# A decoder layer in float32 halves on eight cores: zeros dropped behind half tiles, first weights in places of their own, key blocks added in two pairs

## The chip, the cores and the metric

One Trainium2 chip, all 8 cores. Each core computes 128 of the 1024 tokens' output rows, and no core waits for another. The time of a run is that of the slowest core, in device microseconds. Runs before: median 303.26 us of 3 (303.13 to 303.33).

## What is computed

A hybrid decoder layer on x (1024 tokens x 1024 channels, float32). One projection gives all of the following; two attention mixers are merged by sigmoid gates, and a squared-ReLU MLP follows:

```
q_a, kc, vc, ks, vs, kw, vw, g_a, q_b, k_b, v_b, gate_a, gate_b = jnp.split(u @ w_in, split_offsets(), axis=-1)
k_cmp = compress_blocks(kc[:, idx], pos_k, w1k, w2k)      # blocks of 32 keys, plus pos, through an MLP
v_cmp = compress_blocks(vc[:, idx], pos_v, w1v, w2v)
merged = jax.nn.sigmoid(gate_a) * y_a + jax.nn.sigmoid(gate_b) * y_b
h = layer_norm(alpha * h + merged @ w_out, ln1_g, ln1_b)
ff = jnp.square(jax.nn.relu(h @ w_up)) @ w_down
h = layer_norm(alpha * h + ff, ln2_g, ln2_b)
```

## The kernel before, in words

Each core holds all of x, turned (channels on the partitions), as eight tiles k = 0 to 7 of 128 channels x 1024 tokens; its own 128 tokens are the last (OWN on). Every float32 operand is split in two float32r parts: ScalarE copies the high part (`w_hi`, `xh`), VectorE subtracts it for the low part (`w_lo` over the raw weights, `xl` over the raw x), and TensorE multiplies high by high, high by low and low by high, three matmuls each (`product`, L1271 to L1276).

Weights come in **units** (`UNITS`, L85): kv0 to kv3 (two tiles of 256 columns each: keys and values to be compressed), kb (keys of the second mixer), q0 to q3, v0 and v1, the compression weights, and so on to the MLP. A unit's raw weights go to a place of `RAW_RING`, its high part to one of `HI_RING`. `ring` gives each unit the place that is longest free. `load_unit` (L607) is SyncE's: if the place held a unit before, it waits until TensorE is done with that one (`unit_done`). The first five places, of 8 KB on each partition, take kv0 to kv3 and kb, so q0 waits for kv0, q1 for kv1, and v0 for kb. All loads go through SyncE's one queue, in the order of L627 to L632.

The order on each engine is written out by hand up to the attention. x's first tile comes in two halves (`X_PARTS`, L63), so there are nine parts. ScalarE (L763 to L769) and VectorE (L1014 to L1030) go part by part, with a kv unit ahead of every second tile, then kb, q0 to q3. VectorE's `blocks(0)` (L996) stands between q1 and q2: it waits for kv3's products and adds the position embedding to the keys' blocks in four operations of 64 partitions x 1008 (a pair for each of two groups). Then come q2, q3, v0, the low parts of kb's keys (`keys_low`, L970) and v1.

TensorE (L1302 to L1329) first multiplies zeros (`stay_warm`, L1298: 11 matmuls into an idle bank), then takes the parts as they come: six matmuls for each half tile, each followed by six more of zeros, then twelve for each whole tile; then kb, q0 to q3, and the turned values from v0 and v1 (L1351), ahead of which it waits for `blocks(0)`.

GpSimd (L653) issues four small loads at the start (positions, the compression's second weights, sinks, the query's token), makes the identity and the edge columns, and, when all of `xl` is ready, copies the core's own tokens together (`xoh`, `xol`, L672 and L673). Gate units behind ks are loaded once these copies are made.

Of the kernel before, what the change touches and what calls it, by code (L numbers as in the profile page):

```python
# [21 lines left out]
F32 = mybir.dt.float32  # L22
# [5 lines left out]
P = 128  # L28
# [73 lines left out]
WINDOW_KEYS_AT, TURNS_AT = 147, 77  # L102
RAW_RING = ([(3 + 8 * i, 0, LAST) for i in range(5)] + [(67, INPUT_READ + 6, LAST), (WINDOW_KEYS_AT, U["out0"], LAST)]
            + [(107, U["out1"], LAST), (115, U["out2"], LAST), (QUERIES_AT, U["out3"], LAST)]
            + [(TURNS_AT + 16 * i, U["up3"], LAST) for i in range(2)] + [(177, U["up3"], LAST)])
HI_RING = ([(43 + 8 * i, 0, LAST, 0) for i in range(3)] + [(169 + 8 * i, 0, U["q3"], 0) for i in range(2)]
# [177 lines left out]
def layer(nc, x_t, x_own, key_token, query_token, weights, cmp_w2, cmp_pos, sinks, ln, out):  # L284
# [36 lines left out]

    w_raw = [raw_slot(f"w_raw{i}", at) for i, (at, _, _) in enumerate(RAW_RING)]
    w_lo = [raw_slot(f"w_lo{i}", at, F32R) for i, (at, _, _) in enumerate(RAW_RING)]
    w_hi = [sb(f"w_hi{i}", at, [P, UNIT], F32R) for i, (at, _, _, _) in enumerate(HI_RING)]

# [280 lines left out]
    def _(sp):  # L606
        def load_unit(n):  # L607
            if RAW_BEFORE[n] is not None:

                sp.wait_ge(unit_done, RAW_BEFORE[n] + 1)  # L610
            elif RAW_RING[RAW_SLOT[n]][0] == WINDOW_KEYS_AT:
                sp.wait_ge(scores_done, len(PARTS))
            elif RAW_RING[RAW_SLOT[n]][0] == QUERIES_AT:
                sp.wait_ge(scores_done, len(PARTS))
            elif RAW_RING[RAW_SLOT[n]][0] in (107, 115):
                sp.wait_ge(probs_turned, ATT[5]["block0"])
            elif n >= LATE:
                sp.wait_ge(values_done, BLOCKS)
            elif n > INPUT_READ:

                sp.wait_ge(unit_done, INPUT_READ + 1)
                sp.wait_ge(own_copied, 2)
            source = weights[n].rearrange("p t (h c) -> p (t h) c", c=HALF) if n >= U["up0"] else weights[n]
            sp.dma_start(unit(w_raw, RAW_SLOT, n), source).then_inc(w_loaded[RAW_SLOT[n]], 16)


        for part, (k, cols) in enumerate(X_PARTS):  # L627
            if part == 0 or (k % 2 == 0 and k > 0):
                load_unit(U["kv0"] + k // 2)
# [24 lines left out]
    def _(pool):  # L654
        pool.dma_start(pos_t[:, :, :], cmp_pos).then_inc(pos_in, 16)
        pool.dma_start(w2[:, :, :], cmp_w2).then_inc(w2_in, 16)
        pool.dma_start(sink_row[:, :], sinks.partition_broadcast(P)).then_inc(sinks_in, 16)
        pool.dma_start(query[:, :], query_token).then_inc(query_in, 16)
        pool.memset(ident[:, :], 0.0).then_inc(ident_step, 1)
# [10 lines left out]

        pool.wait_ge(xl_ready, len(X_PARTS))
        pool.tensor_copy(xoh[:, :, :], xh[:, :, OWN:SEQ]).then_inc(own_copied, 1)  # L672
        pool.tensor_copy(xol[:, :, :], xl[:, :, OWN:SEQ]).then_inc(own_copied, 1)  # L673


# [41 lines left out]
    def _(act):  # L717
# [5 lines left out]
        def split_half(n, half):  # L723
            act.wait_ge(w_loaded[RAW_SLOT[n]], 16 * (RAW_USE[n] + 1))
            done_before = HI_RING[HI_SLOT[n]][3]
# [36 lines left out]

        for part, (k, cols) in enumerate(X_PARTS):  # L763
            if part == 0 or (k % 2 == 0 and k > 0):
                split(U["kv0"] + k // 2)
            act.wait_ge(x_loaded[part], 16)
            act.activation(xh[:, k, cols], x_raw[:, k, cols], ACT.Copy).then_inc(xh_ready, 1)  # L767
        for name in ("kb", "q0", "q1", "q2", "q3"):
            split(U[name])  # L769
# [188 lines left out]
    def _(dve):  # L958
# [311 lines left out]
    def _(pe):  # L1270
# [31 lines left out]
        pe.wait_ge(idle_ready, 1)  # L1302
        stay_warm(11)


        for part, (k, cols) in enumerate(X_PARTS):
            n, t = U["kv0"] + k // 2, k % 2
            edges = [slice(c, c + HALF) for c in range(cols.start, cols.stop, HALF)]
            for kind, bank in enumerate((KC_BANK, VC_BANK)):
# [3 lines left out]
                for hi_w, hi_x in ((True, True), (False, True), (True, False)):  # L1313
# [479 lines left out]
```

## Time and profile before

| | us |
|---|---|
| median of 3 runs | 303.26 |
| profiled execution | 302.99 |
| its span on the slowest core (7) | 301.2 |
| spans of the cores 0 to 7 | 299.6, 298.4, 298.0, 300.3, 298.3, 299.9, 297.8, 301.2 |
| TensorE matmul busy, of the span | 286.7 (95%) |
| VectorE busy | 254.8 (85%) |
| ScalarE busy | 215.1 (71%) |
| GpSimd busy | 45.6 (15%) |
| share of the chain that ended last: TensorE | 78% |
| the same: VectorE | 13% |
| the same: DMA | 4% |

The span runs from a core's first to its last instruction; the profiled execution's own time is 1.8 us more. The page is that of core 7. Times in views by core count from that core's own start. "L1275" is a line of the kernel; where a helper issues an instruction, the line is the helper's.

### The profile page before, as it was taken

The numbers are of one execution on the slowest core, as the hardware profiler recorded it, in microseconds if no ns is written. First come the engines' busy times: TensorE is split into PE (matmuls) and PEld (weight loads), VectorE is DVE, ScalarE is ACT, GpSimd is POOL, SyncE is SP. The second block draws the span as 40 slices with busy tenths as digits, with TensorE's granted clock in tenths as the row PEclk, the third lists the DMA queues.
The fourth block names the chain that finished last, engine by engine and source line by source line (L and its number), as shares of the span: only waits on it lengthen the run. The fifth ranks groups of instructions, "written<-read, shape, count | busy, mean of one in ns | idle before, by whom it ended". The sixth has DMA issues, their size and how long they took to land.

```text
span 301.2 us, 4162 instructions; the slowest of 8 cores (297.8 to 301.2 us)
## 1 busy us (share of the span) xinstructions
PE 286.7 (95%) x1478; PEld 236.5 (79%) x1478; DVE 254.8 (85%) x377; ACT 215.1 (71%) x333; POOL 45.6 (15%) x55
## 2 busy tenths in 40 slices
PE   8879999999999999899999999989999999999990
PEld 3458889999998887688888776757788888888880
DVE  2378999997986789999996999899989889889495
ACT  3376559556679598979799993818968879879520
POOL 4003000054011410893353000000000000000000
PEclk9979999999999999999999999999999999999997
DMA  6998489325783078403746999999999999999001
GB/s 192 263 336 283 153 320 317 134 70 196 223 282 139 0 257 302 143 0 141 261 157 222 293 330 339 343 344 346 345 338 307 322 338 344 348 329 347 2 2 70
DMA packets 14949, 71.37 MB, mean 237 GB/s; under 512 B 1424, under 2 KB 1696, under 8 KB 8528
## 3 DMA queue, kind: packets, MB, share of 16 engines
q1 hardware_dynamic: 14480, 70.23, 68.9%
q0 software_dynamic: 304, 0.74, 1.1%
q8 instruction: 12, 0.20, 0.3%
q10 hardware_dynamic: 144, 0.13, 0.1%
q14 instruction: 9, 0.07, 0.1%
HBM read 70.57 MB, written 0.52 MB: 236 GB/s over the span
## 4 chain that ended last, share of the span: by engine, by line
PE 78%; DVE 13%; DMA 4%; ACT 1%; issue 1%; SPq 1%; POOL 1%; DVEq 0%
PE ps L1275 44%; PE ps L1689 13%; PE ps L1323 6%; DVE w_lo L967 4%; DMA x_raw<-x_t 4%; PE ps L1476 3%; PE ps L1463 3%; PE ps L1448 2%; PE ps L1589 2%; DVE pt_lo L1110 2%; DVE p_wc L1094 2%; PE ps L1670 1%; DVE k_slc L975 1%; PE ps L1439 1%; ACT k_slc L738 1%
## 5 line engine op out<-in xcount | busy, mean ns | idle before, releaser
L967 DVE TENSOR_TENSOR w_lo<-w_raw,w_hi 128x1024 fp32r<-128x1024 f32 (+3 forms) x126 | 138.3, 1143 | 12.4 <-ACT w_hi L731 11.7
L731 ACT ACTIVATE w_hi<-w_raw 128x1024 fp32r<-128x1024 f32 (+3 forms) x126 | 117.2, 984 | 14.1 <-DMA w_raw<-w_q 8.0
L1275 PE MATMUL ps<-w_hi,turned_hi 128*128 128x512 f32 (+1 forms) x68 | 26.5, 390 | 0.0
L1275 PE MATMUL ps<-w_hi,turned_lo 128*128 128x512 f32 (+1 forms) x68 | 25.7, 379 | 0.0
L1275 PE MATMUL ps<-w_lo,turned_hi 128*128 128x512 f32 (+1 forms) x68 | 25.7, 377 | 0.0
L1110 DVE TENSOR_TENSOR pt_lo<-ps,pt_hi 128x512 fp32r<-128x512 f32 (+1 forms) x32 | 21.2, 685 | 2.8 <-ACT pt_hi L831 2.6
L831 ACT ACTIVATE pt_hi<-ps 128x512 fp32r<-128x512 f32 (+1 forms) x32 | 18.1, 595 | 1.9 <-PE ps L1463 1.7
L1275 PE MATMUL ps<-w_hi,xh 128*128 128x256 f32 (+3 forms) x56 | 18.6, 333 | 0.0
L1275 PE MATMUL ps<-w_hi,xl 128*128 128x256 f32 (+3 forms) x56 | 18.5, 331 | 0.0
L1275 PE MATMUL ps<-w_lo,xh 128*128 128x256 f32 (+3 forms) x56 | 18.5, 330 | 0.0
L1689 PE MATMUL ps<-w_hi,u_hi 128*128 128x512 f32 x56 | 17.5, 393 | 0.6 <-DVE u_lo L1245 0.6
L1018 DVE TENSOR_TENSOR xl<-x_raw,xh 128x1024 fp32r<-128x1024 f32 (+1 forms) x9 | 10.0, 1107 | 9.2 <-ACT xh L767 9.1
L1689 PE MATMUL ps<-w_lo,u_hi 128*128 128x512 f32 x56 | 17.3, 390 | 0.0
L1689 PE MATMUL ps<-w_hi,u_lo 128*128 128x512 f32 x56 | 17.2, 389 | 0.0
L708 POOL TENSOR_SCALAR p_wc<-p_wc,row_s,gate 128x640 f32<-128x640 f32 (+1 forms) x16 | 15.8, 1001 | 6.1 <-DVE row_s L1105 6.1
L767 ACT ACTIVATE xh<-x_raw 128x1024 fp32r<-128x1024 f32 (+1 forms) x9 | 8.7, 965 | 9.1 <-DMA x_raw<-x_t 9.0
L1275 PE MATMUL ps<-xh,w_hi 128*128 128x320 f32 (+3 forms) x48 | 14.9, 336 | 0.0
L1275 PE MATMUL ps<-xh,w_lo 128*128 128x320 f32 (+3 forms) x48 | 14.8, 336 | 0.0
L1275 PE MATMUL ps<-xl,w_hi 128*128 128x320 f32 (+3 forms) x48 | 14.8, 336 | 0.0
L1275 PEld LDWEIGHTS ps<-w_hi,turned_lo 128*128 128x128 f32 x68 | 12.8, 188 | 2.5
L1275 PEld LDWEIGHTS ps<-w_lo,turned_hi 128*128 128x128 f32 x68 | 12.8, 189 | 2.2
L1275 PEld LDWEIGHTS ps<-w_hi,turned_hi 128*128 128x128 f32 x68 | 12.8, 188 | 2.2
(207 smaller groups left out, 665.6 us busy)
## 6 DMA issues: line engine op xcount, KB each, us to landing
w_raw<-w_up SPq DMA_DIRECT2D x16, 1024.0 KB, 20.0
w_raw<-w_down SPq DMA_DIRECT2D x16, 1024.0 KB, 21.3
w_raw<-w_gate SPq DMA_DIRECT2D x8, 1024.0 KB, 7.3
w_raw<-w_q SPq DMA_DIRECT2D x4, 1024.0 KB, 6.2
w_raw<-w_cmp_w SPq DMA_DIRECT2D x4, 1024.0 KB, 7.2
w_raw<-w_branch SPq DMA_DIRECT2D x4, 1024.0 KB, 5.4
w_raw<-w_out SPq DMA_DIRECT2D x4, 1024.0 KB, 13.8
x_raw<-x_t SPq DMA_DIRECT2D x7, 512.0 KB, 13.5
```

The costliest lines, as they stand in the source:

```text
L708: pool.tensor_scalar(row, row, row_s[:, c:c + 1], 1.0 if what == "swa" else gate[:, column:column + 1], ALU.mult, ALU.mult).then_inc(probs ...
L731: act.activation(hi_of(n)[:, tiles], unit(w_raw, RAW_SLOT, n)[:, tiles], ACT.Copy).then_inc(w_hi_ready, 1)
L767: act.activation(xh[:, k, cols], x_raw[:, k, cols], ACT.Copy).then_inc(xh_ready, 1)
L831: act.activation(pt_hi[t % PT_RING][0:rows, :, :], ps[0:rows, T_BANKS[t % 2], :].rearrange("p (r q) -> p r q", r=R), ACT.Copy).then_inc(pt ...
L967: dve.tensor_tensor(lo_of(n)[:, tiles], unit(w_raw, RAW_SLOT, n)[:, tiles], hi_of(n)[:, tiles], ALU.subtract).then_inc(w_lo_ready, 1)
L1018: dve.tensor_tensor(xl[:, k, cols], x_raw[:, k, cols], xh[:, k, cols], ALU.subtract).then_inc(xl_ready, 1)
L1110: dve.tensor_tensor(pt_lo[t % PT_RING][0:rows, :, :], ps[0:rows, T_BANKS[t % 2], :].rearrange("p (r q) -> p r q", r=R), pt_hi[t % PT_RING] ...
L1275: done = pe.matmul(to, stat, moving[columns], start=first and n == 0, stop=last and n == 2)
L1323: done = pe.matmul(to, (hi_of if hi_w else lo_of)(n)[:, t, columns], (xh if hi_x else xl)[:, k, c], start=k == 0 and hi_w and hi_x, stop=k ...
L1463: done = pe.transpose(ps[0:rows, T_BANKS[t % 2], r * P:(r + 1) * P], probs(u)[:, r, at:at + rows], ident[:, :])
L1476: done = pe.matmul(ps[:, OUT_BANK, :], value_block(u, i)[0:rows], pt[t % PT_RING][0:rows, :, :].rearrange("p r q -> p (r q)"), start=first ...
L1689: done = pe.matmul(ps[:, SUM_BANK[half], :], stat[:, f, :], down_columns(part, n, t, cols), start=j == 0 and f == 0 and i == 0, stop=half ...
```

## The change

What it does:

- TensorE: the two groups of six zero matmuls behind the half tiles go; the first group is 10 in place of 11.
- Places: kv0 to kv3 and kb get small places of their own (147 to 155 KB and up), used once. q0 to q3 and v0 take the five large places first, and their loads wait for nothing.
- kv0 is loaded tile by tile: its first tile ahead of x's first half, its second behind x's first tile; ScalarE and VectorE split it likewise.
- GpSimd: its four small loads come behind the identity and the edges, when the high part of k = 2 is made (`xh_ready` of 4). The copies of the own tokens move from GpSimd to ScalarE, behind kb and ahead of q0.
- VectorE: the keys' additions are issued in two pairs, one ahead of q2 and one behind it.

`HALVED` only writes the same nine parts in another way.

```diff
-X_PARTS = [(0, slice(0, HALF)), (0, slice(HALF, SEQ))] + [(k, slice(0, SEQ)) for k in range(1, KT)]
+HALVED = 1
+X_PARTS = ([(k, slice(half * HALF, (half + 1) * HALF)) for k in range(HALVED) for half in range(2)]
+           + [(k, slice(0, SEQ)) for k in range(HALVED, KT)])
...
+LOADED_FIRST = U["q0"] + 5
...
-RAW_RING = ([(3 + 8 * i, 0, LAST) for i in range(5)] + [(67, INPUT_READ + 6, LAST), (WINDOW_KEYS_AT, U["out0"], LAST)]
+FIRST_AT = {147 + 2 * i: 2 * P * 2 for i in range(KT // 2)} | {155: KT * P}
+RAW_RING = ([(3 + 8 * i, U["q0"], LAST) for i in range(5)] + [(67, INPUT_READ + 6, LAST), (WINDOW_KEYS_AT, U["out0"], LAST)]
...
+            + [(at, n, n) for n, at in enumerate(FIRST_AT)])
...
             if RAW_BEFORE[n] is not None:
                 sp.wait_ge(unit_done, RAW_BEFORE[n] + 1)
+            elif n < LOADED_FIRST:
+                pass
...
         for part, (k, cols) in enumerate(X_PARTS):
-            if part == 0 or (k % 2 == 0 and k > 0):
+            if part == 0:
+                sp.dma_start(raw_of(U["kv0"])[:, 0, :], weights[U["kv0"]][:, 0, :]).then_inc(first_tile_in, 16)
+            elif k == 1 and cols.start == 0:
+                sp.dma_start(raw_of(U["kv0"])[:, 1, :], weights[U["kv0"]][:, 1, :]).then_inc(w_loaded[RAW_SLOT[U["kv0"]]], 16)
+            elif k % 2 == 0 and k > 0 and cols.start == 0:
                 load_unit(U["kv0"] + k // 2)
...
     def _(pool):
-        pool.dma_start(pos_t[:, :, :], cmp_pos).then_inc(pos_in, 16)
-        pool.dma_start(w2[:, :, :], cmp_w2).then_inc(w2_in, 16)
-        pool.dma_start(sink_row[:, :], sinks.partition_broadcast(P)).then_inc(sinks_in, 16)
-        pool.dma_start(query[:, :], query_token).then_inc(query_in, 16)
...
-        pool.wait_ge(xl_ready, len(X_PARTS))
-        pool.tensor_copy(xoh[:, :, :], xh[:, :, OWN:SEQ]).then_inc(own_copied, 1)
-        pool.tensor_copy(xol[:, :, :], xl[:, :, OWN:SEQ]).then_inc(own_copied, 1)
+        pool.wait_ge(xh_ready, HALVED + 3)
+        pool.dma_start(pos_t[:, :, :], cmp_pos).then_inc(pos_in, 16)
+        pool.dma_start(w2[:, :, :], cmp_w2).then_inc(w2_in, 16)
+        pool.dma_start(sink_row[:, :], sinks.partition_broadcast(P)).then_inc(sinks_in, 16)
+        pool.dma_start(query[:, :], query_token).then_inc(query_in, 16)
...
-        for name in ("kb", "q0", "q1", "q2", "q3"):
+        split(U["kb"])
+        act.wait_ge(xl_ready, len(X_PARTS))
+        act.activation(xoh[:, :, :], xh[:, :, OWN:SEQ], ACT.Copy).then_inc(own_copied, 1)
+        act.activation(xol[:, :, :], xl[:, :, OWN:SEQ], ACT.Copy).then_inc(own_copied, 1)
+        for name in ("q0", "q1", "q2", "q3"):
             split(U[name])
...
         dve.wait_ge(unit_done, U["kb"])
-        blocks(0)
-        for name in ("q2", "q3", "v0"):
+        blocks(0, [0])
+        split(U["q2"])
+        blocks(0, [1])
+        for name in ("q3", "v0"):
             split(U[name])
...
         pe.wait_ge(idle_ready, 1)
-        stay_warm(11)
+        stay_warm(10)
...
-            if t == 1:
+            if t == 1 and cols.stop == SEQ:
                 done.then_inc(unit_done, 1)
-            if part < 2:
-                stay_warm(6)
```

How instructions move on three engines. First SyncE's queue at the end of x's tiles, with the places of the raw weights as numbers (w_raw_67 to w_raw_71 are the five large places); before:

```order
L624 DMA w_raw_70<-w_kv 128x512
L630 DMA x_raw<-x_t 128x1024 x2
L624 DMA w_raw_71<-w_kb 128x1024
L624 DMA w_raw_67<-w_q 128x2048
L624 DMA w_raw_68<-w_q 128x2048
L624 DMA w_raw_69<-w_q 128x2048
L624 DMA w_raw_70<-w_q 128x2048
L624 DMA w_raw_71<-w_v 128x1632
L624 DMA w_raw_67<-w_v 128x1632
```

and now (w_raw_83 and w_raw_84 are two of the small places):

```order
L637 DMA w_raw_83<-w_kv 128x512
L647 DMA x_raw<-x_t 128x1024 x2
L637 DMA w_raw_84<-w_kb 128x1024
L637 DMA w_raw_67<-w_q 128x2048
L637 DMA w_raw_68<-w_q 128x2048
L637 DMA w_raw_69<-w_q 128x2048
L637 DMA w_raw_70<-w_q 128x2048
L637 DMA w_raw_71<-w_v 128x1632
L637 DMA w_raw_67<-w_v 128x1632
```

The order of the loads is the same; the query units and v0 no longer come after a unit in the same place, and v1 is the first that does.

ScalarE from kv3 to the second query unit; before:

```order
L731 ACTIVATE w_hi_96<-w_raw_70 128x256 x2
L767 ACTIVATE xh<-x_raw 128x1024 x2
L731 ACTIVATE w_hi_97<-w_raw_71 128x512 x2
L731 ACTIVATE w_hi_93<-w_raw_67 128x1024 x2
L731 ACTIVATE w_hi_94<-w_raw_68 128x1024 x2
```

and now:

```order
L748 ACTIVATE w_hi_106<-w_raw_83 128x256 x2
L786 ACTIVATE xh<-x_raw 128x1024 x2
L748 ACTIVATE w_hi_107<-w_raw_84 128x512 x2
L789 ACTIVATE xoh<-xh 128x1024
L790 ACTIVATE xol<-xl 128x1024
L748 ACTIVATE w_hi_103<-w_raw_67 128x1024 x2
L748 ACTIVATE w_hi_104<-w_raw_68 128x1024 x2
```

The two copies of the own tokens stand between kb and q0 (w_raw_67).

VectorE from the first query unit to v1; before:

```order
L967 TENSOR_TENSOR w_lo_80<-w_raw_67,w_hi_93 128x1024 x2
L967 TENSOR_TENSOR w_lo_81<-w_raw_68,w_hi_94 128x1024 x2
L1003 TENSOR_TENSOR cx_raw_131<-ps,pos_t 64x16x63 x4
L967 TENSOR_TENSOR w_lo_82<-w_raw_69,w_hi_95 128x1024 x2
L967 TENSOR_TENSOR w_lo_83<-w_raw_70,w_hi_96 128x1024 x2
L967 TENSOR_TENSOR w_lo_84<-w_raw_71,w_hi_93 128x816 x2
L975 TENSOR_TENSOR k_lo_swa<-ps,k_hi_swa 64x256 x4
L967 TENSOR_TENSOR w_lo_80<-w_raw_67,w_hi_94 128x816 x2
```

and now:

```order
L990 TENSOR_TENSOR w_lo_85<-w_raw_67,w_hi_103 128x1024 x2
L990 TENSOR_TENSOR w_lo_86<-w_raw_68,w_hi_104 128x1024 x2
L1026 TENSOR_TENSOR cx_raw_141<-ps,pos_t 64x16x63 x2
L990 TENSOR_TENSOR w_lo_87<-w_raw_69,w_hi_105 128x1024 x2
L1026 TENSOR_TENSOR cx_raw_141<-ps,pos_t 64x16x63 x2
L990 TENSOR_TENSOR w_lo_88<-w_raw_70,w_hi_106 128x1024 x2
L990 TENSOR_TENSOR w_lo_89<-w_raw_71,w_hi_103 128x816 x2
L998 TENSOR_TENSOR k_lo_swa<-ps,k_hi_swa 64x256 x4
L990 TENSOR_TENSOR w_lo_85<-w_raw_67,w_hi_104 128x816 x2
```

Two of the four additions (cx_raw) have moved behind q2's low halves; everything ahead and behind keeps its place.

## Rows read from the trace of the kernel before

**Rows 1.** The cores: span and mean granted clock of each.
```profile
core 0: 299.6 us, clock 0.995
...
core 3: 300.3 us, clock 0.992
...
core 7: 301.2 us, clock 0.988
```
**Rows 2.** The chain of waits, core 7: start us, us, what.
```profile
3.06 12.44 DMA x_raw<-x_t
...
16.73 18.38 PE ps L1323 x72
```
**Rows 3.** The chain of waits, core 3.
```profile
20.61 11.21 DMA w_raw<-w_q
...
31.85 1.07 ACT w_hi L731
```
**Rows 4.** VectorE's timeline, core 3: start us, us, engine, line, operation, out<-in.
```profile
35.22 4.91 DVE L1003 TENSOR_TENSOR cx_raw<-ps,pos_t 64x1008 f32<-64x1008 f32 x4
```
**Rows 5.** TensorE's timeline, core 3; in brackets idle before it and its end.
```profile
31.30 0.28 PE L1275 MATMUL ps<-xh,w_hi 128*128 128x256 f32 x1
...
41.44 0.50 PE L1275 MATMUL ps<-w_hi,xh 128*128 128x512 f32 x1 [1.64 <-DVE w_lo L967]
...
49.54 0.45 PE L1275 MATMUL ps<-xh,w_hi 128*128 128x384 f32 x1 [0.27 <-DVE w_lo L967]
```
**Rows 6.** VectorE's timeline, core 0.
```profile
28.96 1.01 DVE L1022 TENSOR_SCALAR sink_neg<-sink_row 128x8 f32<-128x8 f32 x1
...
34.48 4.91 DVE L1003 TENSOR_TENSOR cx_raw<-ps,pos_t 64x1008 f32<-64x1008 f32 x4
```
**Rows 7.** GpSimd's timeline, core 0.
```profile
28.45 1.50 POOL L673 CAST xol<-xl 128x1024 fp32r<-128x1024 f32 x1
```
**Rows 8.** ScalarE's timeline, core 0.
```profile
14.46 1.06 ACT L767 ACTIVATE xh<-x_raw 128x1024 fp32r<-128x1024 f32 x1 [0.98 <-DMA x_raw<-x_t]
...
25.93 1.16 ACT L731 ACTIVATE w_hi<-w_raw 128x512 fp32r<-128x512 f32 x2 [0.19 <-DMA w_raw<-w_kb]
28.66 2.01 ACT L731 ACTIVATE w_hi<-w_raw 128x1024 fp32r<-128x1024 f32 x2 [1.58 <-DMA w_raw<-w_q]
31.10 2.01 ACT L731 ACTIVATE w_hi<-w_raw 128x1024 fp32r<-128x1024 f32 x2 [0.43 <-DMA w_raw<-w_q]
```
**Rows 9.** ScalarE's timeline, core 3.
```profile
25.15 1.15 ACT L731 ACTIVATE w_hi<-w_raw 128x512 fp32r<-128x512 f32 x2 [0.19 <-DMA w_raw<-w_kb]
28.53 2.01 ACT L731 ACTIVATE w_hi<-w_raw 128x1024 fp32r<-128x1024 f32 x2 [2.23 <-DMA w_raw<-w_q]
```
**Rows 10.** ScalarE's timeline, core 7.
```profile
25.86 1.16 ACT L731 ACTIVATE w_hi<-w_raw 128x512 fp32r<-128x512 f32 x2 [0.20 <-DMA w_raw<-w_kb]
28.36 2.01 ACT L731 ACTIVATE w_hi<-w_raw 128x1024 fp32r<-128x1024 f32 x2 [1.34 <-DMA w_raw<-w_q]
```
**Rows 11.** TensorE's timeline, core 7.
```profile
10.14 1.47 PE L1300 MATMUL ps<-idle 128*128 128x512 bf16 x6
...
16.73 0.70 PE L1323 MATMUL ps<-xh,w_hi 128*128 128x512 f32 x2 [2.35 <-ACT xh L767]
...
34.94 0.28 PE L1275 MATMUL ps<-xh,w_hi 128*128 128x256 f32 x1
```
**Rows 12.** Windows of core 7; behind the engines: granted clock, DMA share, GB/s.
```profile
0.00:16.00 16.00, 12.77 (x47) 6.55 (x47) 4.50 (x8) 5.53 (x9) 3.28 (x13) 1.00 0.80 236
16.00:35.00 19.00, 18.27 (x73) 14.71 (x74) 16.23 (x18) 12.80 (x17) 2.88 (x2) 0.91 0.82 283
...
18.00:19.00 1.00, 1.00 (x3) 0.81 (x4) 1.00 (x1) 0.80 (x3) 0.00 (x0) 0.50 0.83 272
```
**Rows 13.** DMA of core 7 up to 16 us: queue, one issue.
```profile
q0 software_dynamic: 160, 0.22, 9.9%
...
query<-query_token POOLq DMA_DIRECT2D x1, 0.5 KB, 8.8
```

More of the change, by code:

```diff
@@ L102 @@
 WINDOW_KEYS_AT, TURNS_AT = 147, 77
-RAW_RING = ([(3 + 8 * i, 0, LAST) for i in range(5)] + [(67, INPUT_READ + 6, LAST), (WINDOW_KEYS_AT, U["out0"], LAST)]
+FIRST_AT = {147 + 2 * i: 2 * P * 2 for i in range(KT // 2)} | {155: KT * P}
+RAW_RING = ([(3 + 8 * i, U["q0"], LAST) for i in range(5)] + [(67, INPUT_READ + 6, LAST), (WINDOW_KEYS_AT, U["out0"], LAST)]
             + [(107, U["out1"], LAST), (115, U["out2"], LAST), (QUERIES_AT, U["out3"], LAST)]
-            + [(TURNS_AT + 16 * i, U["up3"], LAST) for i in range(2)] + [(177, U["up3"], LAST)])
+            + [(TURNS_AT + 16 * i, U["up3"], LAST) for i in range(2)] + [(177, U["up3"], LAST)]
+            + [(at, n, n) for n, at in enumerate(FIRST_AT)])
 HI_RING = ([(43 + 8 * i, 0, LAST, 0) for i in range(3)] + [(169 + 8 * i, 0, U["q3"], 0) for i in range(2)]
@@ L320, in raw_slot, with raw_place @@
         return sb(name, at, [P, UNIT], dt)
-    w_raw = [raw_slot(f"w_raw{i}", at) for i, (at, _, _) in enumerate(RAW_RING)]
-    w_lo = [raw_slot(f"w_lo{i}", at, F32R) for i, (at, _, _) in enumerate(RAW_RING)]
+    def raw_place(name, i, dt=F32):
+        at, first, last = RAW_RING[i]
+        return sb(name, at, [P, FIRST_AT[at]], dt) if first == last else raw_slot(name, at, dt)
+    w_raw = [raw_place(f"w_raw{i}", i) for i in range(len(RAW_RING))]
+    w_lo = [raw_place(f"w_lo{i}", i, F32R) for i in range(len(RAW_RING))]
     w_hi = [sb(f"w_hi{i}", at, [P, UNIT], F32R) for i, (at, _, _, _) in enumerate(HI_RING)]
@@ L411, in layer @@
     w_loaded = [sem(f"w_loaded{i}") for i in range(len(RAW_RING))]
+    first_tile_in = sem("first_tile_in")
     w_hi_ready = sem("w_hi_ready")
@@ L723, in split_half @@
         def split_half(n, half):
-            act.wait_ge(w_loaded[RAW_SLOT[n]], 16 * (RAW_USE[n] + 1))
+            if n == U["kv0"] and half == 0:
+                act.wait_ge(first_tile_in, 16)
+            else:
+                act.wait_ge(w_loaded[RAW_SLOT[n]], 16 * (RAW_USE[n] + 1))
             done_before = HI_RING[HI_SLOT[n]][3]
@@ L763, in _ @@
         for part, (k, cols) in enumerate(X_PARTS):
-            if part == 0 or (k % 2 == 0 and k > 0):
+            if k < 2 and cols.start == 0:
+                split_half(U["kv0"], k)
+            elif k % 2 == 0 and cols.start == 0:
                 split(U["kv0"] + k // 2)
@@ L994, in values_low, with blocks @@
                               ALU.subtract).then_inc(v_lo_ready, 1)
-        def blocks(kind):
+        def blocks(kind, groups=range(KV)):
             dve.wait_ge(pos_in, 16)
             dve.wait_ge(edge_ready, kind + 1)
-            for g in range(KV):
+            for g in groups:
                 for parity in range(2):
@@ L1014, in _ @@
         for part, (k, cols) in enumerate(X_PARTS):
-            if part == 0 or (k % 2 == 0 and k > 0):
+            if k < 2 and cols.start == 0:
+                split_half(U["kv0"], k)
+            elif k % 2 == 0 and cols.start == 0:
                 split(U["kv0"] + k // 2)
```

## The prediction

> **What bounds the kernel now.** I began with the view by cores, because the time is that of the slowest of eight: the spans reach from 298 to 301.2 us, and core 7 is the last [rows 1]. The profiled execution took 302.99 us, 1.8 more than its span; the median of the runs is 303.26, so I take every difference from 301.2 and subtract it from 303.26. One execution's cores differ by more than this change can move, so the question is what fixes the end of each core.
>
> The chain of waits of core 7 answers for the last core [rows 2]. It goes through the landing of x's third tile (k = 2) at 15.50 us, ScalarE's high part, and then TensorE without a pause from 16.73 us on with the products for kv (L1323); those of kb (L1275) follow. The first products of kb start at 34.94 us [rows 11]. I call that moment K; core 7 ends 301.2 - 34.9 = 266.3 us behind it.
>
> The other seven cores have another chain; core 3 shows it [rows 3]. TensorE was early, and the chain waits for the second query unit (q1): it lands at 31.85, ScalarE makes its high half, VectorE the low ones, and VectorE's additions for the keys' blocks (L1003) start at 35.22 [rows 4]. I call that start E; it is 3.4 us after ScalarE begins q1. Behind E, VectorE works through additions, q2, q3, v0, the low parts of kb's keys and v1, and TensorE waits for v1's first low half until 49.54, 14.3 us after E [rows 5]. The spans bear this out: core 3 is 300.3 - 35.2 = 265.1 us behind E, core 0 299.6 - 34.5 = 265.1 as well [rows 1, 4, 6]. **So a core ends at E + 265.1 or at K + 266.3, whichever is later.** Core 3 (K = 31.30, [rows 5]) would by K end at 297.6, so E decides, with 2.7 us of room for K. On core 7 K decides. A gain must move K on core 7 and E on the others.
>
> **The change, part by part.**
>
> *Zeros behind the half tiles* (two times six matmuls gone). A group takes 1.47 us [rows 11]. On core 7 both lie ahead of the stall for k = 2, worth nothing there. On the others TensorE reaches K up to 2.9 us earlier, but v1's low half does not come earlier for that, so its wait grows instead. Alone: 0. What is late next is VectorE, through E.
>
> *POOL's four small loads moved behind the high part of k = 2.* Their queue took 9.9% of 16 engines over the first 16 us, or 1.58 us of all engines, and the last of them (query) landed 8.8 us after it was issued at the start [rows 13], so all of it was ahead of k = 2's landing. Bounds for k = 2's landing: 0 (another engine's packets ended it) to 1.58 us earlier. I take 1.2, nearer the upper end, as all these packets precede it. Core 7's K becomes 33.7 and its TensorE-bound end 301.2 - 1.2 = 300.0. For E nothing is won: the loads come back at 14 to 19 us, and q0 and q1 land at 28 to 32 [rows 3, 8, 10], behind the same bytes as before. The Trainium skill's page DMA: Bandwidth & Descriptors (section Queues, rings and completion order) says that each engine takes turns between its queues packet by packet. By that rule too the moved loads take their share from x's later tiles and the query units; were they served in idle moments instead, E would fall by up to the same 1.58 us.
>
> *First weight units in small places, q0 to q3 and v0 loaded without a wait.* q1 was issued on core 3 at 20.6, when kv1 was done, and landed 11.2 us later [rows 3]. I read this as a full queue, not as a late issue: kb and q0 were still coming in meanwhile (ScalarE starts them at 25.15 and 28.53, [rows 9]). So q0 and q1 land as before; q2, q3 and v0 land earlier, but VectorE reaches them after that anyway. 0, with VectorE's queue as the cover; were VectorE quicker by 2 us, this would be worth what it covers.
>
> *kv0's first tile by itself, ten zeros in place of eleven ahead.* TensorE's start comes some 0.4 us earlier; k = 2 still has the same bytes ahead. 0.
>
> *Own tokens' copies (xoh, xol) from POOL to ScalarE.* It has two sides. VectorE loses a hindrance: on core 0 the negation of eight numbers took 1.01 us, starting at 28.96 and ending when POOL's second copy did [rows 6, 7]. That delayed the low parts of q0, hardly E. ScalarE gets two operations of 128x1024 between kb and q0. A pair of that size takes 2.01 us [rows 8]; POOL needed 1.5 for one [rows 7], which I keep as the upper bound (3.0 for both). On core 0 kb's high part ends at 25.93 + 1.16 = 27.09, the copies at 29.1, q0 starts at 29.3 (an estimate of 0.2 for the handing over) in place of 28.66, q1 2.44 behind it at 31.7 in place of 31.10 [rows 8], E at 35.1 in place of 34.5: core 0 ends at 300.2. On core 7 the same from 27.02 [rows 10]: q0 at 29.2, q1 at 31.7, E at 35.1, end 300.2. On core 3 kb ends at 26.3, the copies at 28.3, when q0 lands at 28.5 [rows 9]: nothing, 300.3. **This part costs core 0 0.6 us and limits what core 7 can gain.**
>
> *VectorE's additions in two pairs around q2.* The same instructions in another order. q2's low half comes 2.4 us earlier and TensorE's wait at 41.44 on core 3, 1.64 us, goes [rows 5]; v1 stays at E + 14.3, so the wait there grows by as much: 0.
>
> **Sum.** Core 7: 301.2 to 300.2; core 0: 299.6 to 300.2; core 3: 300.3. The slowest of several near 300.3 is a bit later, by an estimate 0.1: 300.4, so 0.8 less. 303.26 - 0.8 = **302.5 us**. About 0.2% (0.6 us) is what a measurement of this kernel can tell from no change.
>
> **Rivals.**
> 1. *Everything lands earlier.* If the moved loads cost less in their new place (small packets among x's first, small ones), q0 and q1 too come up to 1.58 us earlier, and E with them on all cores: 302.5 - 1.6 = 300.9. For it: core 7's engines were busy to 0.80 and moved 236 GB/s up to 16 us, then 0.82 and 283 [rows 12]. Against it: the same bytes still precede q1. 0.20.
> 2. *No relief for core 7.* k = 2's landing is tied to something other than POOL's loads; K stays at 34.9, the other parts are hidden: 303.2. For it: core 0 had the same POOL loads and began k = 2 at 14.46 [rows 8]. 0.24.
> 3. *Slower: TensorE's clock.* The groups of zeros kept TensorE busy at the start. On core 7 it stood idle 2.35 us before 16.73 [rows 11], and the granted clock then was 0.50 in the stretch at 18 to 19 us [rows 12] (1.2 in place of 2.4 GHz); this cost about 1.6 us of K. Without zeros there are idle gaps also behind both half tiles. If the clock falls there and returns only after a second such stretch behind k = 2, K on core 7 gets 1.6 later than 34.9, and the time 303.26 + 1.6 = 304.9. It decides from the point where K passes E - 1.2, about 34 us on a slow core. For it: an idle gap did this once; against it: core 3 has 2.7 us of room. 0.14. The Trainium skill's page TensorE: Matmul & The Clock Gate (What's actually happening) says that the slow state is the default and that activity releases it, which speaks against this part of the change; by that rule the low clock would come on several cores, and where K stays below E - 1.2 it costs nothing.
>
> **Numbers.** My forecast has 0.42, a quarter of it (0.10) ending within 0.2%. Faster: 0.32 + 0.20 = 0.52. Same: 0.10 + 0.24 = 0.34. Slower: 0.14. The likeliest time is 302.5. The range reaches down to rival 1's 300.9 and up through rival 2 to 303.7, which leaves out most of rival 3.
>
> **What would show it.** In the profile after: k = 2's high part on the last core no later than 14.5 us; two copies on ScalarE between kb and q0, and q0 starting at 29.2 or later where kb is late; q1 still at 31 to 32 us on the slow cores; spans equal to E + 265; a longer wait of TensorE at v1, none at q2. The prediction is wrong if E on the slow cores moves by over a microsecond either way (then landings, not ScalarE, count), if TensorE has no wait at v1, or if the granted clock is half for more than one stretch.

## The result and the profile after

The changed kernel takes 305.34 us (median of 4 runs, 305.13 to 305.47) where the kernel before takes 303.26: a ratio of 1.007, 95% interval 1.0053 to 1.0088. It is **slower by 0.7%**, and the prediction (302.5 us, range 300.9 to 303.7, faster) was wrong in sign and range. The profiled execution took 305.29 us, 1.9 more than its slowest span. Executions in which the cores of a die show a lower clock and the time is some per cent longer are left out of every time and ratio here, and on the chip of e1 to e4 every execution was of that kind (318.4 us for the kernel before), so of those four only the landings of the first 40 us are read.

The view by cores, which answers to [rows 1]:
```profile
core 0: 300.7 us, clock 0.988
...
core 4: 300.0 us, clock 0.986
core 5: 303.4 us, clock 0.989
...
core 7: 303.3 us, clock 0.990
```
Cores 5 and 7 are 3 us behind the rest. In the other three runs it is another two or three of the eight, so it is not one core that is always late. The chain of waits of core 5 (start us, us, what) has the form of [rows 3], not of [rows 2]:
```profile
10.26 24.30 DMA w_raw<-w_q
...
34.59 1.07 ACT w_hi L748
...
38.04 1.11 DVE cx_raw L1026
...
46.57 11.68 PE ps L1302 x60
```
It goes through q1's landing, as the prediction wanted, but 2.7 us later than on core 3 before. ScalarE's timeline on core 5 (in brackets idle before and who ended it) shows what is late:
```profile
17.75 1.06 ACT L786 ACTIVATE xh<-x_raw 128x1024 fp32r<-128x1024 f32 x1 [0.53 <-DMA x_raw<-x_t]
...
22.49 1.06 ACT L786 ACTIVATE xh<-x_raw 128x1024 fp32r<-128x1024 f32 x1 [3.06 <-DMA x_raw<-x_t]
26.97 1.06 ACT L786 ACTIVATE xh<-x_raw 128x1024 fp32r<-128x1024 f32 x1 [3.42 <-DMA x_raw<-x_t]
28.67 1.15 ACT L748 ACTIVATE w_hi<-w_raw 128x512 fp32r<-128x512 f32 x2 [0.65 <-DMA w_raw<-w_kb]
29.73 1.04 ACT L789 ACTIVATE xoh<-xh 128x1024 fp32r<-128x1024 f32 x1
30.68 1.04 ACT L790 ACTIVATE xol<-xl 128x1024 fp32r<-128x1024 f32 x1
31.63 1.99 ACT L748 ACTIVATE w_hi<-w_raw 128x1024 fp32r<-128x1024 f32 x2
34.59 2.01 ACT L748 ACTIVATE w_hi<-w_raw 128x1024 fp32r<-128x1024 f32 x2 [0.97 <-DMA w_raw<-w_q]
```
ScalarE starts x's tile k = 5 at 17.75 us, the next at 22.49 and the last at 26.97, with over 3 us of waiting for each of the two; kb, q0 and q1 follow. The last tile is that late on cores 5 and 7 alone: on the six others it starts between 23.5 and 24.5. Before, core 3 had kb at 25.15 [rows 9]. VectorE's first additions on core 5 (E) and TensorE's timeline there, in place of [rows 4, 5]:
```profile
37.95 2.42 DVE L1026 TENSOR_TENSOR cx_raw<-ps,pos_t 64x1008 f32<-64x1008 f32 x2
40.41 2.36 DVE L990 TENSOR_TENSOR w_lo<-w_raw,w_hi 128x1024 fp32r<-128x1024 f32 x2
42.80 2.45 DVE L1026 TENSOR_TENSOR cx_raw<-ps,pos_t 64x1008 f32<-64x1008 f32 x2
45.29 4.20 DVE L990 TENSOR_TENSOR w_lo<-w_raw,w_hi 128x1024 fp32r<-128x1024 f32 x4
```
```profile
31.32 0.28 PE L1302 MATMUL ps<-xh,w_hi 128*128 128x256 f32 x1
...
41.69 0.50 PE L1302 MATMUL ps<-w_hi,xh 128*128 128x512 f32 x1 [1.72 <-DVE w_lo L990]
46.57 0.50 PE L1302 MATMUL ps<-w_hi,xh 128*128 128x512 f32 x1 [1.82 <-DVE w_lo L990]
```
The low parts at 40.41 are q2's, those from 45.29 on q3's and v0's. So TensorE's two waits are for q2 (until 41.69) and for q3 (until 46.57); at v1 it does not wait on this core. K is at 31.32 and has 5.4 us of room; the core ends 303.4 - 37.95 = 265.45 us behind E. Core 7, the last of [rows 2, 11], lost its old trouble and got the new one. Its TensorE timeline:
```profile
11.12 0.70 PE L1350 MATMUL ps<-xh,w_hi 128*128 128x512 f32 x2 [1.83 <-ACT xh L786]
...
30.96 0.28 PE L1302 MATMUL ps<-xh,w_hi 128*128 128x256 f32 x1
```
K went from 34.94 to 30.96, E to 37.78. So the question is what kept the queues from delivering between 18 and 26 us. Windows of core 5 (behind the engines: granted clock, DMA share, GB/s), under them the same of core 4 and then of core 3, neither of which was late:
```profile
18.00:20.00 2.00, 2.00 (x11) 1.65 (x10) 1.64 (x3) 1.43 (x3) 0.00 (x0) 1.00 1.30 288
20.00:22.00 2.00, 2.00 (x11) 1.65 (x10) 0.74 (x3) 0.00 (x0) 0.00 (x0) 1.00 0.61 100
22.00:24.00 2.00, 2.00 (x11) 1.65 (x10) 0.42 (x1) 1.06 (x1) 0.00 (x0) 1.00 0.65 209
```
```profile
12.00:14.00 2.00, 2.00 (x6) 1.54 (x5) 1.34 (x4) 1.06 (x1) 0.02 (x1) 0.50 1.01 282
...
18.00:20.00 2.00, 2.00 (x10) 1.66 (x9) 1.69 (x2) 1.06 (x1) 0.00 (x0) 1.00 0.98 316
20.00:22.00 2.00, 2.00 (x10) 1.68 (x9) 1.50 (x3) 0.73 (x2) 0.00 (x0) 1.00 1.03 397
22.00:24.00 2.00, 2.00 (x10) 1.65 (x10) 0.58 (x1) 1.54 (x2) 0.00 (x0) 1.00 1.06 428
```
```profile
20.00:22.00 2.00, 2.00 (x11) 1.65 (x10) 1.38 (x4) 1.06 (x1) 0.00 (x0) 1.00 0.93 126
22.00:24.00 2.00, 2.00 (x10) 1.67 (x9) 0.84 (x1) 0.00 (x0) 0.00 (x0) 1.00 1.10 326
```
At 20 to 22 us core 5 moved 100 GB/s although loads were waiting in SyncE's queue, core 4 397. From 22 to 24 us core 5 moved 209 GB/s, and its 16 engines were busy for only 0.65 of the time. Core 3 had the first of these two stretches (126 GB/s) and not the second (326), and ended at 300.7. The DMA view of core 5 from 12 to 26 us (packets, MB, share of 16 engines; below KB and us to landing), and that of core 4:
```profile
q1 hardware_dynamic: 1055, 3.47, 74.3%
q0 software_dynamic: 160, 0.22, 17.0%
...
sink_row<-sinks POOLq DMA_DIRECT2D x1, 4.0 KB, 9.0
query<-query_token POOLq DMA_DIRECT2D x1, 0.5 KB, 10.5
```
```profile
q1 hardware_dynamic: 1255, 4.63, 94.4%
q0 software_dynamic: 160, 0.22, 6.0%
```
GpSimd's four small loads are the same 160 packets on both, and took 0.170 x 14 = 2.38 us of all engines on core 5 and 0.84 on core 4. In the packet records of the trace the surplus lies in one load. Of the sinks row (one row of 32 bytes in DRAM, read for all 128 partitions; 16 packets of 256 bytes) a packet took on the mean, in ns, by core:
```
                         c0    c1    c2    c3    c4    c5    c6    c7
before (at the start)   103    72   229   135   124    44   477   297
after                   645   912    18  1247    18  1401    18  1299
```
On core 5 between 12 and 32 us a packet of 4 KB (x) took 0.20 us on the mean and one of 8 KB (query weights) 0.37. Here 256 bytes took 1.4 us, 16 times within some 3 us. The moved loads' packets came on core 5 from 17.9 us on, later than the 14 to 19 us of the prediction, just as x's last tiles were due.

### The profile page after: what moved, and what is told of

Same layout as the page of the kernel before. It is cut to its first block, busy times and chain, and to the rows that moved or that the text cites. A ratio compares the mean times of both kernels' runs of the same rounds, so it can differ in the third digit from the quotient of the medians.

```text
span 303.4 us, 4138 instructions; the slowest of 8 cores (299.8 to 303.4 us)
## 1 busy us (share of the span) xinstructions
PE 286.5 (94%) x1465; PEld 235.4 (78%) x1465; DVE 253.2 (83%) x377; ACT 216.7 (71%) x335; POOL 42.5 (14%) x53
## 4 chain that ended last, share of the span: by engine, by line
PE 72%; DVE 13%; DMA 8%; SPq 3%; ACT 1%; issue 1%; POOL 1%; DVEq 0%
PE ps L1302 41%; PE ps L1714 13%; DMA w_raw<-w_q 8%; DVE w_lo L990 5%; PE ps L1501 4%; PE ps L1488 4%; PE ps L1473 2%; PE ps L1614 2%; SPq L647 2%; PE ps L1464 1%; DVE cx_raw L1026 1%; DVE pt_lo L1137 1%; SPq L637 1%; PE ps L1695 1%; DVE k_slc L998 1%
## 5 line engine op out<-in xcount | busy, mean ns | idle before, releaser
L1302 PE MATMUL ps<-w_hi,xh 128*128 128x256 f32 (+3 forms) x56 | 19.6, 351 | 3.5 <-DVE w_lo L990 3.5
L1302 PE MATMUL ps<-w_lo,xh 128*128 128x256 f32 (+3 forms) x56 | 19.2, 344 | 0.0
L1302 PEld LDWEIGHTS ps<-w_hi,xh 128*128 128x128 f32 x56 | 10.8, 194 | 5.3 <-DVE w_lo L990 4.7
```

The source lines that it names most:

```text
L1302: done = pe.matmul(to, stat, moving[columns], start=first and n == 0, stop=last and n == 2)
```

## The experiments

The first four ran together on one chip, and only their landings are read. All ratios of the others are to the kernel before on the same chip (302.1 to 302.3 us there).

**e1.** The queries wait for their old moment again; all else as changed.
```diff
             elif n < LOADED_FIRST:
-                pass
+                if n >= U["q0"]:
+                    sp.wait_ge(unit_done, n - U["q0"] + 1)
```


> The changed kernel, but q0 to q3 and v0 are loaded only when kv0, kv1, kv2, kv3 and kb are done, as before. Theory Flood (loads issued at once at 10 to 14 us crowd x6, x7, kb, q0 and q1 on some cores): x7 and kb land on the last core by 25 and 26 us again, E falls from 37.9 to 35.5, time about 303.0. Theory Loads (GpSimd's four small loads now fall between x5 and q1): nothing changes for x6, x7 and q1, time 305.0 to 305.6. Theory Copies (ScalarE's copies ahead of q0): the same, 305.0 to 305.6.

The last tile of x still came as late as 27.4 us, and E at up to 37.3. So the queries that no longer wait are not what delays x.

**e2.** The four small loads first on GpSimd, ahead of its first memset, as before the change.
```diff
-        pool.wait_ge(xh_ready, HALVED + 3)
-        pool.dma_start(pos_t[:, :, :], cmp_pos).then_inc(pos_in, 16)
...
+        pool.dma_start(pos_t[:, :, :], cmp_pos).then_inc(pos_in, 16)
...
         pool.memset(ident[:, :], 0.0).then_inc(ident_step, 1)
```


> The changed kernel, but GpSimd's four small loads stand at the start again. Theory Loads: x6's high part starts at 20 to 21 us as before, not 22 to 23, x7 by 24.7 on the last core, E at 35.3, time about 302.8. Theory Flood: x2 lands 1 us later than in the changed kernel, x6 to q1 as late as there on the last core, time 305 or a little more. Theory Copies: 305.

The last tile of x by 24.2 us everywhere, E by 35.1 but for core 0 (38.2), where k = 2 came at 15.4 and K was at 37.95.

**e3.** Both edits.

> Both undone together: query units wait, small loads at the start; what stays are the removed zeros, the split of kv0, the copies on ScalarE and the additions in two pairs. Theory Copies: q0 starts at 29.3 where kb is late, E at 35.1 to 35.5 and more, time 303.5 or above. Flood and Loads both: the loss is gone, 302.6 to 303.3.

x by 23.5, E from 33.4 to 34.3.

**e4.** The kernel before, with only the four loads moved from the start to behind k = 2's high part.
```diff
+        pool.wait_ge(xh_ready, 4)
+        pool.dma_start(pos_t[:, :, :], cmp_pos).then_inc(pos_in, 16)
...
         pool.wait_ge(xl_ready, len(X_PARTS))
```


> The kernel before with one edit: the four small loads wait for the high part of k = 2. Theory Loads: x6 at 22 to 23 us, x7 at up to 27, q1 0.7 to 2.5 us later, time 304.3 to 305.3. Theory Flood: x2 a microsecond earlier, q1 as before, time 302.5 to 303.3.

On core 3 x's last tile at 24.7, kb at 27.75 and E at 37.8, on the others E from 33.1 to 35.4: the late core is there with this one part of the change.

**e5 to e8** time the same on another chip. e5 is e4's kernel, e6 e2's, e7 e3's; e8 is the kernel before with only the copies on ScalarE:
```diff
+        split(U["kb"])
+        act.wait_ge(xl_ready, len(X_PARTS))
+        act.activation(xoh[:, :, :], xh[:, :, OWN:SEQ], ACT.Copy).then_inc(own_copied, 1)
+        act.activation(xol[:, :, :], xl[:, :, OWN:SEQ], ACT.Copy).then_inc(own_copied, 1)
-        for name in ("kb", "q0", "q1", "q2", "q3"):
+        for name in ("q0", "q1", "q2", "q3"):
```


> The kernel before with one edit, the four small loads behind the high part of k = 2 (timed again, on another chip). Theory Loads: x6 3.5 us or more behind x5 on several cores, E of the last core at 36 to 38, time 304.3 to 305.8. Theory Flood: as the kernel before or faster, 302.5 to 303.3.

> The changed kernel with the four small loads at the start again (timed again). Theory Loads: x6 2 to 3 us behind x5, E at most 35.3, time 302.3 to 303.3. Theory Flood or Copies: 304.5 or above.

> As e6, and the query units' loads wait for the kv units again (timed again). Theory Loads: the same time as e6, within 0.4 us, since q1 lands behind the same bytes. Theory Flood: over a microsecond faster than e6.

> The kernel before with one edit, the own tokens' copies on ScalarE between kb and q0. Theory Copies: q0 at 29.2 where kb ends at 27, E of cores with late kb 0.6 us later, time 303.3 to 304.0. Theory Loads: no part in the loss, at most 303.6; VectorE's kb low parts get shorter, 1.3 in place of 2.1 us.

e5: 304.75 us, **1.0078** [1.0051, 1.0105]. e6: 302.66, 1.0006 [0.9985, 1.0027]. e7: 303.05, 1.0020 [1.0002, 1.0039]. e8: 302.29, 1.0000 [0.9974, 1.0025]. One part of the change alone, the place of four loads of 212 KB together, gives the whole loss, and undoing it takes it back. The other parts together are worth nothing measurable (e6), and e8 shows none of the loss that the copies alone were to bring by one theory (303.3 us or more). ScalarE's timeline on core 1 of e5, with x's last two tiles, and the windows of that core:
```profile
21.04 1.06 ACT L769 ACTIVATE xh<-x_raw 128x1024 fp32r<-128x1024 f32 x1 [1.39 <-DMA x_raw<-x_t]
26.80 1.06 ACT L769 ACTIVATE xh<-x_raw 128x1024 fp32r<-128x1024 f32 x1 [4.70 <-DMA x_raw<-x_t]
```
```profile
20.00:22.00 2.00, 2.00 (x11) 1.65 (x10) 0.84 (x3) 0.96 (x1) 0.00 (x0) 1.00 0.87 98
22.00:24.00 2.00, 2.00 (x11) 1.65 (x10) 1.23 (x1) 0.10 (x1) 0.00 (x0) 1.00 0.58 215
```
It is core 5's picture from the profile after, in the other kernel, with the same two stretches.

**e9 to e12** start from the changed kernel and ask what about the four loads it is. e9: only w2 (192 KB) late, the three others at the start. e10: w2 at the start, the three others late. e11: the three at the start, w2 near 60 us:
```diff
         pool.wait_ge(q_turned, 2)
+        pool.dma_start(w2[:, :, :], cmp_w2).then_inc(w2_in, 16)
```
e12: all four late, issued by ScalarE behind its high part of k = 2 (`act.dma_start`), so on a hardware queue.

> The changed kernel, but of GpSimd's four small loads only w2 (192 KB) stays behind the high part of k=2; the positions, the sinks and the query token are issued at the start again. Theory 'bytes': w2's packets, turn by turn with the hardware queue, are what holds x6, x7 and kb up; then this run loses as much as the changed kernel (ratio to the kernel before 1.006 to 1.008, core with the latest x7 at 26.5 us or later). Theory 'small pieces': the cost lies in the three small loads, whose pieces per partition are 4 to 128 bytes; then this run is at 1.000 to 1.003 and x7 lands by 25 us on every core.

> The opposite split: w2 at the start, the positions, the sinks and the query token (20.5 KB together) behind the high part of k=2. Theory 'bytes': 1.000 to 1.003, x7 by 25 us. Theory 'small pieces': 1.006 to 1.008, x7 at 26.5 us or later on one or two cores, and a stretch of 2 us near 20 to 24 us in which the core's queues move 100 GB/s or less.

> The changed kernel with the positions, the sinks and the query token at the start, and w2 far behind, once the queries are turned (near 60 us; it is needed at the compression, near 97 us). If w2's bytes cost time wherever they meet the inputs, this is the fastest so far: 0.5 to 0.8 us less than the kernel with all four at the start (that was 1.0006 of the kernel before), so a ratio of 0.997 to 0.999. If the loads' place costs nothing as long as it is not behind k=2, the ratio is 1.000 to 1.001.

> The changed kernel, its four small loads at the same moment (behind the high part of k=2), but issued by ScalarE on its own hardware queue. Theory 'software queue' (it is GpSimd's software-built queue that holds the transfers up): x7 by 25 us, ratio 1.000 to 1.003, less some tenths for what ScalarE pays to issue them. Theory 'place' (any small load thrown among full queues at that moment does it): x7 at 26 us or later on one or two cores, ratio 1.006 or more.

e9: 303.66 us, 1.0049 [1.0029, 1.0068]. e10: 304.05, 1.0055 [1.0036, 1.0073]. e11: 303.00, 1.0013 [0.9995, 1.0032]. e12: 304.01, 1.0055 [1.0035, 1.0074]. Neither pure theory of e9 and e10 holds: 192 KB and 20.5 KB each cost half a per cent when late. But only e10 has the hole. In e9 the slowest cores had k = 2 late (15.4 us on core 6), as before the change, and from x's tile 5 to its tile 7 it took 4.5 to 5.0 us there against 3.8 and 3.9 in e11 on the two cores latest at k = 2. That is 0.7 to 1.2 us more, of which w2's own packets are 0.6 (4.3 to 4.6% of 16 engines over 14 us). In e10 it took 8.5 to 9 us on three cores and 3.5 to 5.2 on the others. In e9 and e11 w2 no longer stands ahead of the sinks row at the start, and there the row's packets took up to 1.76 us (e9, core 2) and 1.72 us (e11, core 0) on the mean; so e9 is not w2's place alone, and e11, which shares this, is the better measure beside it. The DMA view, 12 to 26 us, of core 1 and then of core 3 of e10:
```profile
q1 hardware_dynamic: 1110, 3.71, 77.3%
q0 software_dynamic: 95, 0.02, 14.3%
```
```profile
q1 hardware_dynamic: 1284, 4.84, 99.3%
q0 software_dynamic: 96, 0.02, 1.0%
```
The same 20.5 KB took 2.0 us of all engines on one core and 0.14 on the other. Packet by packet, it is the sinks row again: 1880, 1381, 1775 and 1702 ns on cores 1, 2, 4 and 7, and 18 ns on the four others. e12 says that the kind of queue doesn't save it. Its profiled execution is its fastest one (302.52): the sinks row goes as 128 packets of 32 bytes, which took 9 ns at most on every core, so there is no hold; yet on core 6 the queues moved only 206 GB/s at 20 to 22 us, with the engines busy for 0.76 of the time. Where the loss sat in its slower executions isn't shown. e11's hope of a gain from w2's bytes is not borne out by its interval.

**e13 to e16** test the sinks row itself. e13: the kernel before, only this load late. e14: the changed kernel, loads late, but each partition reads a row of its own (the same 4 KB into the same places); e15: the same with the loads at the start; e16: the kernel before with this edit alone.
```diff
-        pool.dma_start(sink_row[:, :], sinks.partition_broadcast(P)).then_inc(sinks_in, 16)
+        pool.dma_start(sink_row[:, :], sinks).then_inc(sinks_in, 16)
...
-    shared["sinks"] = np.ascontiguousarray(sink_logits[0])
+    shared["sinks"] = np.ascontiguousarray(np.broadcast_to(sink_logits[0], (P, HEADS)))
```


> The kernel before, with only the load of the sinks row (4 KB, one row of 32 bytes for all 128 partitions) moved behind the high part of k=2; the three others stay at the start. Theory 'shared row': its 16 packets hold each of the 16 DMA engines for 1.2 to 1.9 us on two to four cores, x7 lands there at 26 us or later, and the ratio to the kernel before is 1.004 to 1.008 from 4 KB alone. Theory 'any small load': 4 KB of 212 KB can cost no more than 0.3 us: 0.999 to 1.001.

> The changed kernel as it is, four loads late, but the sinks come from an array with one row for each partition (the same 4 KB into the same places, 128 different addresses). Theory 'shared row': the packets of the sinks take under 0.1 us on every core, x7 by 25 us, E by 36.3, and the time is 302 to 303.2 us where the kernel before has 302.3 to 303.3 (ratio 0.998 to 1.001). Theory 'full queues': nothing changes, 1.006 to 1.008, and the packets still take over 1 us on the late cores.

> The changed kernel with the four loads at the start and the sinks from 128 rows. With the shared row at the start the slowest core had its k=2 part at 15.0 us and the others at 11 to 12, which made 1.0006. Theory 'shared row': that late core goes, k=2 starts by 13 us on every core, and the ratio is 0.995 to 0.998. If the late k=2 has another cause (w2's bytes), it stays at 15 us and the ratio at 1.000 to 1.001.

> The kernel before with nothing changed but the sinks from 128 rows. Theory 'shared row': its slowest core is the one whose k=2 part comes at 15.5 us; without the shared row it comes earlier there, and the ratio is 0.995 to 0.999. Otherwise 1.000.

e13: 302.67 us, 0.9995 [0.9974, 1.0016]. e14: 302.94, 1.0026 [0.9998, 1.0054]. e15: 302.11, 0.9994 [0.9972, 1.0016]. e16: 301.32, **0.9946** [0.9926, 0.9965]. The packets of the sinks row (mean ns by core):
```
                              c0    c1    c2    c3    c4    c5    c6    c7
e13 shared row, alone late    18  1678  1184    18  1589    18  1504    18
e14 own rows, late           262    18   126    18    18   183   158    18
e16 own rows, at the start    88   439    18   551   281    77    18   519
```
Late, the shared address makes the long hold: with own rows the mean is 0.26 us at most (single packets up to 1.2). The time of e14 is 1.0026 of the kernel before where the changed kernel had 1.0070, 0.0044 less; the two were timed apart and their intervals just touch, so this is likely and not certain. e14 and e15 both came out above what I expected if the row were all (0.998 to 1.001, and 0.995 to 0.998); in e15 k = 2 still came at 14.4 us on core 5. The DMA view of e13, 12 to 26 us, cores 4 and 5, has the cleanest pair, since nothing else of GpSimd's runs there:
```profile
q1 hardware_dynamic: 1174, 4.14, 89.3%
q0 software_dynamic: 32, 0.00, 11.4%
```
```profile
q1 hardware_dynamic: 1276, 4.85, 101.2%
q8 instruction: 1, 0.02, 0.4%
q0 software_dynamic: 32, 0.00, 0.2%
```
4 KB took 0.114 x 14 = 1.6 us of all engines, or 0.03. On core 4 the row's packets fill 0.95 of the 16 engines' time from 20 to 21 us, and the hardware queue has 0.04. Yet e13's time is that of the kernel before, against my expectation of 1.004 to 1.008. Its windows of core 4 show what is different there:
```profile
20.00:22.00 2.00, 2.00 (x11) 1.65 (x10) 1.23 (x1) 0.66 (x3) 0.00 (x0) 1.00 0.53 166
22.00:24.00 2.00, 2.00 (x10) 1.67 (x9) 0.76 (x2) 1.06 (x3) 0.00 (x0) 1.00 1.05 342
```
The hold comes, but at once after it the queue moves 342 GB/s; on core 5 of the changed kernel and core 1 of e5 it goes on at 209 and 215 for two more microseconds. This second stretch, and not the hold, is what the late cores have in common. In the profiles of the changed kernel, e5 and e10 it is there on seven cores (174 to 215 GB/s over 2 us, engines busy for 0.46 to 0.65 of the time), and these seven have the longest spans of their executions, 302.2 to 304.7 us. The cores with the hold alone ended by 301.1 in the same three profiles, core 3 after the change (1.25 us a packet) and core 2 of e10 (1.38) among them. e10 has the stretch with w2 at the start, so it does not need w2; e9 (w2 alone late) and e13 (the row alone late) do not have it; e14 has a milder form without the long hold (225 GB/s and 0.65 on core 6 at 20 to 22 us). What is left is the positions' or the query token's load among x's last tiles, or one of them with the row. No run separated these, and what the engines waited for in it isn't shown.

e16's packets at the start are no shorter than the shared row's in the trace before (439 to 551 ns on three cores), so its gain of half a per cent is measured (5 runs), but its way is not shown.

**e17 and e18.** e15 lies half a per cent behind e16. e17 is e15 with the two copies back on GpSimd; e18 is e16 with w2 near 60 us, as in e11.

> The changed kernel with the four loads at the start, the sinks from 128 rows, and the two copies of the own tokens back on GpSimd; left of the change are no zeros, the small places without waits, the split first unit, and the additions in two pairs. Theory 'copies': q1's low part on VectorE comes 1 us earlier on the core that sets the end, and with it the first addition; the ratio to the kernel before goes from 0.9994 to 0.995 to 0.997. Theory 'early queries' (the query units are in the queues without a wait, and the pairs): the copies are hidden, the ratio stays at 0.998 to 1.000.

> The kernel before with the sinks from 128 rows (0.9946 of the kernel before) and w2 loaded far behind, once the queries are turned. If w2's 192 KB at the start cost what its bytes take (0.7 us at 270 GB/s), k=2 starts 0.5 to 0.8 us earlier on every core and the ratio is 0.992 to 0.9935, the fastest of all; if other bytes fill the place, it stays at 0.9940 to 0.9955.

e17: 302.33 us, 1.0011 [0.9987, 1.0036]: the copies are not it. In the traces of the changed kernels with own rows and the loads first (e15, e17) q1's high part starts 3.4 us after q0's on the mean of the cores, in e16 and e18 2.66 and 2.46, in e7, whose queries wait, 2.59, and in e6, whose queries don't, 3.26; E follows q1's high part by 3.37 on nearly every core. That points at the queries in the queue without a wait, but e7 against e6 showed no gain, so this stays open. e18: 300.71 us, 0.9961 [0.9940, 0.9982], in the same range as e16: it beats both kernels of this case, as e16 does, and moving w2 adds nothing that shows. In e16 core 4 is the last, at 299.5 us.

## Why the prediction was wrong

**The step that failed** is the second half of the part on POOL's loads: "For E nothing is won: the loads come back at 14 to 19 us, and q0 and q1 land at 28 to 32 [rows 3, 8, 10], behind the same bytes as before." I put the term at 0 for E, with up to 1.58 us of gain as the only other way. It measured +2.7 us on the slowest core's E (35.22 to 37.95), and e5 shows that this step alone gives 1.0078. I had priced the loads by bytes and by the engine time that they took at the start (1.58 us), and taken both as a property of the loads. They are not: the same 160 packets took 0.84 us on core 4 and 2.38 on core 5 of one execution. That the place of the four loads is the cause is shown, by e5 and e6. What in it costs the time is shown only in part. The sinks row's shared address gives the hold; e14 puts it at some 0.0044 of the 0.0070, but e13, with the same hold and no loss, and e12, with a loss and no hold in its one profile (that of its fastest execution), speak against the hold as the whole cause. The late cores are those on which the engines stood partly idle for two more microseconds, and the cause of that stays open. w2 late has a price of its own, by e9 against e11 some 0.0036 (these intervals overlap a little too). At the start the same loads stood before the first tiles, and the delay there went into K, which had room on most cores.

**The rule of turns.** I argued from the Trainium skill (DMA: Bandwidth & Descriptors, section Queues, rings and completion order) that each engine takes turns between its queues packet by packet, so that the moved loads only take their share. The trace agrees: on core 4 of e13, while the row's packets fill 0.95 of the engines' time, the hardware queue has 0.04 and then all of it again. My own addition was that a small packet makes a short turn, and that one fell: here 256 bytes took 1.4 us where 8 KB took 0.37.

**The rule E + 265.1 or K + 266.3** held: core 0 ends 265.1 after E, core 5 265.45, and K decides nowhere in the changed kernel; on e16's last core, K is 33.34 and the end 266.2 behind it. The slip in its reading of rows 3 (q1 lands at 31.82; 31.85 is ScalarE's start) changes nothing.

**K on core 7** was predicted at 33.7 and came at 30.96: the loads' relief for k = 2 was mis-sized as well (1.2 us; k = 2's high part at 12.4 in place of 15.5 or later), in the other direction. Landings of one core move by a microsecond or two from one execution to the next, but in e5, where only the loads moved, no core's k = 2 started later than 12.7 us either. It bought nothing, since E was the later term. **The copies on ScalarE** took 1.04 us each on core 5, q0 started as soon as the second ended, and by the time (e8) they cost nothing, against my 0.6 us on core 0: that term needs a core whose kb is late and whose q0 is not, and such a core was not the last one. **Small places and no waits: 0**, borne out by e6 (1.0006) within its interval; e15 and e17 against e16 leave a doubt of half a per cent once the sinks row no longer covers it. **Zeros:** on cores 0, 2 and 4 the granted clock did fall to 0.50 (1.2 GHz) for a stretch between 10 and 16 us (core 4 at 12 to 14 us, the first row of its windows, behind 1.89 us without work before 11.27), as rival 3 feared. But the price was paid by K, and K had room: those cores ended at 300.0 to 300.7. Rival 3's time (304.9) was near the truth for a cause that wasn't it, which is luck. On the late cores 5 and 7 the clock was at 0.50 once more at 48 to 50 us, behind waits of 1.72 us for q2 and 1.8 for q3; they ended 265.4 and 265.5 us behind E, the others 265.1 to 265.3. **Pairs:** this step was wrong in its parts. q2's low half came early, and yet TensorE waited for it on core 5 (1.72 us, until 41.69), since E itself was late; then it waited for q3 (1.82, until 46.57), whose low half now stands behind the second pair, and not at all at v1. On core 0 it waited 1.45 us for q3 and 0.70 at v1, against 0.29 at v1 alone before. By the ends behind E the new order gained and lost nothing that shows, as the sum had it.

Of the three things that I named as proof against me, the first came: E on the slow cores moved by over a microsecond. The second came too on those cores: TensorE has no wait at v1 on cores 5 and 7. The third, the half clock for more than one stretch, came on no core in the first 20 us. I had listed a later E as a way to be wrong and given it no chance: no rival priced the moved loads as a loss.

## What to carry to other kernels

A load's price is not its bytes: before moving one, look at its packets' own durations on every core, and above all at a DRAM row that is read for all partitions. Giving each partition a row of its own is worth a try: it made the kernel before 0.5% faster (e16, and e18 with w2 moved as well), though in the changed kernel with its loads at the start no gain shows clear of the intervals (e15, 0.9994, against e6, 1.0006). And where a transfer moves from before the inputs to among them, bound it on the side of a loss too: at the start it delays what has room, later it delays what has none.

## What the chip did that I had not expected

- 16 packets of 256 bytes, all from the same 32 bytes of DRAM, took 18 ns each on some cores and 0.6 to 1.9 us on the mean (one of them 2.5) on others in the same execution, and on core 4 of e13 they held nearly all of the 16 engines' time for a microsecond. With 128 different rows the mean stayed below 0.3 us at the same moment. At the start the difference isn't there: 0.04 to 0.48 us with the shared row in the kernel before, 0.02 to 0.55 with own rows (e16), and up to 1.76 with the shared row where w2 does not stand ahead of it (e9). That several cores read the row at the same time is suggested by the pattern (late, four or five cores hit, the others at 18 ns), but no run separated one core's 128 reads from the eight cores' together.
- After such a hold the 16 engines stood partly idle for two more microseconds on some cores (174 to 215 GB/s, busy 0.46 to 0.65) and moved 326 to 373 GB/s at once on others, with the query's load behind it on both. With the row alone late (e13) it was at once on all four cores.
- The effect was as large on a hardware queue by the time (e12, 1.0055), though there the row went as 128 packets of 32 bytes of 9 ns each, without a hold.
